# Shared expert's down projection in front of the routed experts' loop instead of behind it

**Trace summary.** The page is one execution under the profiler, slowest core; times in us unless marked ns, Lnnn a source line. Parts: engine busy times, 40 slices in busy tenths (PEclk is TensorE's granted clock), DMA queues, the critical chain, the costliest instruction groups (busy, mean ns, idle before and its releaser), DMA issues.

```text
span 1916.3 us, 19662 instructions
## 1 busy us (share of the span) xinstructions
PE 1790.5 (93%) x7359; PEld 1130.1 (59%) x7359; DVE 472.9 (25%) x1124; ACT 309.0 (16%) x511; POOL 153.9 (8%) x249
## 2 busy tenths in 40 slices
PE   6999999999799999999979899986989999999996
PEld 4868777686585444444467555554868444444464
DVE  3224131432530000000044334453123000000015
ACT  3120111101220111111024222211041111111103
POOL 0100000000011010000121200010002000000020
PEclk8999999999899999999989899987989999999997
DMA  9867473845615999998452300012530899999831
GB/s 354 320 207 243 149 252 106 297 148 187 236 45 209 352 335 340 336 331 299 156 194 67 93 1 1 1 56 91 201 133 11 327 333 336 331 335 340 294 126 45
DMA packets 190896, 393.60 MB, mean 205 GB/s; under 512 B 9725, under 2 KB 56741, under 8 KB 190702
## 3 DMA queue, kind: packets, MB, share of 16 engines
q1 hardware_dynamic: 161300, 325.32, 48.6%
q0 software_dynamic: 16832, 50.60, 6.9%
q10 hardware_dynamic: 12698, 16.75, 2.6%
HBM read 355.08 MB, written 37.50 MB: 205 GB/s over the span
## 4 chain that ended last, share of the span: by engine, by line
PE 89%; DVE 5%; ACT 3%; issue 2%; DMA 1%; SPq 0%; ACTq 0%; DVEq 0%
PE PS L372 83%; PE PS L673 1%; DVE xT L1626 1%; PE PS L700 1%; ACT arena L976 1%; PE PS L406 1%; PE PS L867 1%; ACT shape_tables_sb L976 1%; PE PS L616 1%; DVE rs L1332 1%; DMA arena<-x_sample 0%; DVE arena L1717 0%; DVE arena L1607 0%; PE PS L947 0%; DVE hT L1335 0%
## 5 line engine op out<-in xcount | busy, mean ns | idle before, releaser
L372 PE MATMUL PS<-wring,arena 128*128 128x512 f32 (+1 forms) x1792 | 688.3, 567 | 4.4 <-ACT arena L976 2.6
L372 PEld LDWEIGHTS PS<-wring,arena 128*128 128x128 f32 (+1 forms) x1792 | 295.5, 180 | 350.3 <-issue 346.3
L372 PE MATMUL PS<-hT,wring 128*128 128x260 f32 (+1 forms) x1696 | 382.5, 388 | 12.9 <-ACT hT L1021 12.2
L372 PEld LDWEIGHTS PS<-hT,wring 128*128 128x128 f32 (+1 forms) x1696 | 323.3, 192 | 68.8 <-issue 16.4
L976 ACT ACTIVATE arena<-PS 128x1024 f32<-128x1024 f32 (+7 forms) x123 | 106.2, 892 | 558.8 <-PE PS L372 510.4
L372 PE MATMUL PS<-arena,wring 128*128 128x260 f32 (+1 forms) x704 | 164.4, 392 | 14.8 <-issue 7.1
L372 PEld LDWEIGHTS PS<-arena,wring 128*128 128x128 f32 (+1 forms) x704 | 131.8, 190 | 49.3 <-issue 14.3
L1586 DVE TENSOR_TENSOR arena<-arena,PS 128x512 f32<-128x512 f32 x32 | 22.0, 688 | 553.2 <-PE PS L372 553.2
L372 PE MATMUL PS<-arena 1*128 1x256 f32 (+5 forms) x480 | 117.6, 440 | 4.0 <-issue 2.2
L372 PEld LDWEIGHTS PS<-arena 128*128 128x128 f32 (+1 forms) x480 | 71.7, 205 | 40.8 <-issue 23.4
L1111 ACT ACTIVATE arena<-PS 128x512 f32<-128x512 f32 x32 | 19.1, 598 | 408.7 <-PE PS L372 408.7
(11 more groups left out here) (245 smaller groups left out, 1183.1 us busy)
## 6 DMA issues: line engine op xcount, KB each, us to landing
wring<-moe_w_gate SPq DMA_DIRECT2D x32, 2048.0 KB, 9.0
wring<-moe_w_up SPq DMA_DIRECT2D x32, 2048.0 KB, 10.0
wring<-moe_w_down SPq DMA_DIRECT2D x32, 2048.0 KB, 10.1
wring<-w_ada SPq DMA_DIRECT2D x24, 2048.0 KB, 13.8
wring<-ret_w_in SPq DMA_DIRECT2D x16, 1024.0 KB, 8.9
y_rows<-arena POOLq DMA_DIRECT2D x32, 512.0 KB, 8.2
wring<-state_ret SPq DMA_DIRECT2D x8, 1024.0 KB, 8.0
out_state_s<-wring ACTq DMA_DIRECT2D x8, 1024.0 KB, 10.2
```

The lines of the kernel that those rows point to most:

```text
L372: return pe.matmul(out, lhsT=lhsT, rhs=rhs, start=start, stop=stop)
```

**Starting point.**

| what | value |
|---|---|
| time, median of 3 runs | 1923.77 us (1920.23 to 1926.03) |
| profiled execution, its own time | 1917.86 us |
| its span | 1916.3 us |
| granted TensorE clock, mean | 0.96 |
| TensorE matmuls busy | 1790.5 us (93%) |
| VectorE, ScalarE, GpSimd busy | 25%, 16%, 8% |
| DMA | 393.60 MB, mean 205 GB/s |
| down projection of the shared expert on the chain, first and second layer | 28.33 us from 949.30, 28.33 us from 1844.29 |

**Task.**

```python
def moe_ffn(h, router_w, router_bias, w_gate, w_up, w_down, ws_gate, ws_up, ws_down):
    t = h.reshape(B * S, D)
    ...                                   # gates: top 2 experts of the best group, normalised
    hid = jax.nn.silu(jnp.einsum('td,edf->tef', t, w_gate)) * jnp.einsum('td,edf->tef', t, w_up)
    hid = hid * gates.astype(hid.dtype)[..., None]
    routed = jnp.einsum('tef,efd->td', hid, w_down)
    shared = (jax.nn.silu(t @ ws_gate) * (t @ ws_up)) @ ws_down
    return (routed + shared).reshape(B, S, D)

# in run_trunk, for each of the two layers:
        h = modulate(rmsnorm(x, P['norm_ffn_g'][l]), sh2, sc2)
        x = x + g2[:, None, :] * moe_ffn(h, ...)
```

**Change tried.** The load of the shared down weights, its eight groups of matmuls and the eight residual additions stand in front of the experts' loop. The two combines that were interleaved with the residuals stand alone behind the loop. Since one load fewer is made behind the loop, the ring slots of the gathered rows shift by two, and the waits in front of the next loads change: the first load behind the first layer's loop waits for the first weighting, the fourth for the last combine, and GpSimd's page loads for the last combine too.

```diff
@@ y_pair
-            w = W[:, (L[l]["base"] + i - 1) % 6, :]
+            w = W[:, (L[l]["base"] + i + 1) % 6, :]
             return w[:, 0:D], w[:, D:2 * D]
@@ TensorE, moe(l)
                 used(("wsg", l))
                 used(("wsu", l))
-
+                w = w3(load(("wsd", l), [(lambda w: w3(w, FT, D), ktile(A["shared_w_down"][l]))]), FT, D)
+                pe.wait_ge(s["shT_ready"], FT)
+                for t in range(DT):
+                    project(("sd", l, t), "dve", [w[:, k, t * P:(t + 1) * P] for k in range(FT)],
+                            [shT[:, k, :, :] for k in range(FT)])
+                used(("wsd", l))
 
                 base = len(loads) % 6
...
                 pe.wait_ge(s["yout_ready"], turns * 2 + 2)
 
-                w = w3(load(("wsd", l), [(lambda w: w3(w, FT, D), ktile(A["shared_w_down"][l]))]), FT, D)
-                pe.wait_ge(s["shT_ready"], FT)
-                for t in range(DT):
-                    project(("sd", l, t), "dve", [w[:, k, t * P:(t + 1) * P] for k in range(FT)],
-                            [shT[:, k, :, :] for k in range(FT)])
-                used(("wsd", l))
@@ VectorE, moe(l)
                     settled("sh")
                     dve.sem_inc(s["shT_ready"], 1)
+                gate = 48 * l + 40
+                for t in range(DT):
+                    residual(("sd", l, t), t, gate)
+                dve.wait_ge(x_updated, xup[0])
                 psX = PS[:, 4, :]
...
                 dve.wait_ge(s["w_used"], turns * 6 + 7)
-                gate = 48 * l + 40
...
-                for t in range(DT):
-                    residual(("sd", l, t), t, gate)
-                    if t in (4, 6):
-                        combine(t // 2 - 2)
-                dve.wait_ge(x_updated, xup[0])
+                for i in range(2):
+                    combine(i)
                 for i in range(5):
                     add_back(l, i, gate)
                     if i + 2 < 5:
                         combine(i + 2)
@@ GpSimd
             moe(0)
             pool.wait_ge(s_pt, 16)
+            pool.wait_ge(L[0]["comb_ready"], 5)
             for b in range(NS):
@@ SyncE
                 free_slot(k)
-                if k == L[0]["prior"] + 1:
+                if k == L[0]["prior"]:
+                    sp.wait_ge(L[0]["first_weighted"], 1)
+                if k == L[0]["prior"] + 3:
                     sp.wait_ge(L[0]["comb_ready"], 5)
```

**Effect.** Change in run time: +1.6%.

The changed kernel takes 1954.35 us (median of 4 runs, 1949.59 to 1955.84) against 1923.4 us before (median of 4 runs, 1920.23 to 1926.03): 1.57% slower, ratio 1.0157, 95% interval 1.0133 to 1.0181, or +31 us. The profiled execution took 1953.19 us.

A forecast was written before the change was run, and what follows sets the result against it. TensorE was taken to bound the kernel (93% of the span), but behind the experts' loop the projection also covers gathers. Fronts +59, tails -24, loads +2 gave +37 us: 1960 us predicted, range 1948 to 1970.

The forecast's parts named there:

- The front has no wait to fill: In front of the experts' loop: the moved projection costs 28.33 us plus about 1.2 us hand-over, 29.5 us a layer.
- Behind the loop the projection is cover: Behind the experts' loop: the projection hides the expert-row gathers; without it that chain stands open, the norm starting near 981.
- The size of the tail: Behind the loop: some 2 us a gather, eight in by about 972.6, then some 8 us more; 12 us earlier a layer.
- second case: Behind the loop: gathers land as fast as issued, add-backs set the end, about 13.5 us a layer earlier; sum +32 us.
- the +37 us: Whole kernel, likeliest sum: 59 us for both fronts, less 24 for both tails, plus 2 for the first layer's loads.
- its norm at 981: First layer's tail: without the projection the norm would start near 981, 12 us earlier than 993.09.
- Loads beside the gathers: First layer's tail: next weights' loads, about 3.3 MB, go out beside later gathers and may take 2 us or more back.
- The strongest way to a faster kernel: Both tails shrink by 28.3 us, the projection fills 2.3 us fronts, attention saves some 5 us: about 1914 us; faster 0.03.

**Why the prediction was right, and where its sizes were off.**

The main cause. In each layer the 28.3 us down projection moved from a place where 14.6 us of it were covered to a place where none of it is. In front of the experts' loop TensorE had waited for only 1 us between the up projection and the first block, so the projection lengthened that stage by 29.4 us. Behind the loop it had run while the last block was stored and gathered; without it the tail, from the last expert matmul's end to the next norm's first matmul, shrank by only 12.6 us in the first layer and 13.5 us in the second. That is +32.8 us by the traces, and +31 us measured (1954.35 against 1923.4 us). With the projection left out altogether (and the shared expert's part of the output with it) the old order takes 1892.93 us and the new one 1897.9 us: the same work costs 29 us in the old place (1922.19 - 1892.93) and 56 us in the new one (1954.35 - 1897.9).

- The front has no wait to fill, so the projection costs its length and one more hand-over there, 29.5 us a layer. Right: 29.5 and 29.4 us by the two traces, 28.3 of them matmuls. The granted clock is 1.00 in the new stretch (590 to 620), and the matmuls take 28.31 us there against 28.33 behind the loop, so the projection runs no slower in front.

- Behind the loop the projection is cover, and without it the gather chain stands open and sets the end. Right: with the projection left out of the old order the tail was still 31.2 us, with half of it 31.9 us, with all of it 44.9 us. These three lengths fit a tail that is the longer of two paths: the projection with the add-backs behind it, or the store and the gathers with the same add-backs behind them. The second path is there in any case, so some 14 us of projection are free behind the loop, and what exceeds them is paid nearly in full (13.0 us for the second 14.0).

- The size of the tail was off. The prediction took 2 us for each gather, from the landing of the first and the third, and let the eighth set the end: 12 us saved a layer, less 2 us in the first for contention, so 22 in all. Measured: 12.6 + 13.5 = 26.1 us. In the second layer the gathers after the first pair land faster than that. ScalarE's weightings in that tail show it (start, us, instruction, idle before it and what ended it):

```profile
1901.85 1.15 ACT L1136 ACTIVATE arena<-arena 128x1024 f32<-128x1024 f32 x1 [9.15 <-DMA arena<-y_rows,didx]
1905.93 1.15 ACT L1136 ACTIVATE arena<-arena 128x1024 f32<-128x1024 f32 x1 [2.93 <-DMA arena<-y_rows,didx]
1908.74 1.15 ACT L1136 ACTIVATE arena<-wring,arena 128x1024 f32<-128x1024 f32 x1 [1.66 <-DMA wring<-y_rows,didx]
1911.29 1.15 ACT L1136 ACTIVATE arena<-wring,arena 128x1024 f32<-128x1024 f32 x1 [1.40 <-DMA wring<-y_rows,didx]
1914.49 1.15 ACT L1136 ACTIVATE arena<-wring,arena 8x1024 f32<-8x1024 f32 x1 [2.05 <-PE PS L740]
```

  The first, third, fifth and seventh gather land 4.1, 2.8 and 2.6 us apart, so about 1.3 us each at the end, not 2. From the second combine at 1907.51 to the end of the add-backs the chain is VectorE alone, and the last weighting waits for TensorE's turn, no longer for a transfer. So the add-backs set the end in the second layer; the prediction had that as its second case, with a sum of +32 us, and the measured +31 us is nearer to it than to the +37 us that it took as the likeliest.

  In the first layer the eighth gather did set the end, as the prediction had it (chain of waits in the first tail after: start us, us, what):

```profile
989.27 8.97 DMA wring<-y_rows,didx
...
998.33 1.28 DVE arena L1609
999.62 2.08 DVE xT L1625 x8
```

  It landed at 998.24, 13.6 us after the first gather could be weighted (984.68), which is the predicted 2 us a gather. That agreement is luck: here the next weights were loaded beside the gathers, and without such loads, in the second layer, the later gathers took 1.3 us. The prediction's slow gathers and its price for the loads were together too much: by its norm at 981 the first tail would take 32.8 us (from 948.20), or 34.8 with its 2 us for contention, and it took 32.3.

- Loads beside the gathers take some of the first tail back. Right in kind, and near the 2 us set for it: the first tail after is 0.9 us longer than the second (32.3 against 31.4 us), and with the projection left out of both orders it is 2.2 us longer with the early loads than without them (33.4 against 31.2 us). The timeline of the first tail after shows the two kinds of transfer side by side:

```profile
984.68 1.15 ACT L1136 ACTIVATE arena<-arena 128x1024 f32<-128x1024 f32 x1 [9.13 <-DMA arena<-y_rows,didx]
...
985.85 0.39 SPq L1947 DMA_DIRECT2D wring<-mla_w_dkv  x1
986.29 0.58 SPq L1947 DMA_DIRECT2D wring<-mla_w_dq  x1
...
995.88 1.15 ACT L1136 ACTIVATE arena<-wring,arena 128x1024 f32<-128x1024 f32 x1 [2.49 <-DMA wring<-y_rows,didx]
...
998.33 1.28 DVE L1609 SCALAR_TENSOR_TENSOR arena<-wring,arena 128x1024 f32<-128x1024 f32 x1 [0.65 <-DMA wring<-y_rows,didx]
```

  The fourth combine still waits 0.65 us for its gather in this tail; in the second tail the same combine waited only for VectorE. The seventh gather could be weighted 11.2 us after the first here (984.68 to 995.88), and 9.4 us after it in the second tail (1901.85 to 1911.29). With the projection left out of both orders it was 12.4 us in the first tail beside the early loads (957.34 to 969.76) and 9.3 us without them (957.03 to 966.30). The Trainium skill, "DMA: Bandwidth & Descriptors", section "Issuing engines are not separate DMA queues", says that transfers started by different engines run on the same 16 DMA engines and interleave; the trace agrees: beside loads that SyncE starts, GpSimd's seventh gather came in 1.8 us later than in the second tail, with 0.82 of the DMA engines' time taken against 0.42. What the loads cost, 0.9 to 2.2 us, is read from single traces; the measured times are too close to settle it (1897.9 and 1892.93 us, with intervals that overlap).

- The strongest way to a faster kernel was that both tails shrink by the whole 28.3 us, the projection fills the 2.3 us between the first block's turning and the first expert matmul, and earlier loads spare the attention stage some waits. It did not come so: the tails shrank by less than half of that. The gap in front of the first expert matmul is still 2.35 us (1537.13 to 1539.48). The attention stage was not shorter by anything clear of its spread: with the loads of the change it took 499.9 us, and 498.8 with the projection left out; with the loads and waits of before it took 494.6 us in the one trace of before, and 501.0 with only the second layer changed, 500.9 with the projection split, and 501.0 with it left out. So the 5.3 us that this stage is longer in the pair of traces are not the change's doing. The profiled execution of before was itself a quick one, 1917.86 us at a median of 1923.77.

**What to carry to other kernels.**

Work of the bounding engine that depends on nothing nearby costs least where that engine would otherwise wait for a chain of other engines' latencies: store, gather, weight, combine. Before moving it, read two numbers: how long the engine waits at the new place (here 1 us), and how long the tail becomes when the work is gone, which is not the tail minus the work (here 31 us, not 17). Cover saturates: half of this projection hid the gathers as well as the whole of it, so only the part up to the latency is free there.

A row of a GpSimd gather ends when its issue ends, so read its landing from who waits for it. Here the row says 0.97 us at 1897.51, and ScalarE could start on the data at 1901.85, 4.3 us after the gather's start. The Trainium skill, "Perfetto Trace Analysis", section "DMA Instruction — SWDGE (GPSIMD)", states the same: such a row ends with the descriptors' generation, not with the data; the trace agrees by those 4.3 us.

**What was not expected of the hardware.**

The same short matmuls ran at different granted clocks from execution to execution, just after TensorE had stood still. The first sixteen matmuls of the first layer's loop follow a wait of 1.29 us in every trace. They took 8.80 us in the trace of before and 7.11 us after: the granted clock at their start was 0.55 before (594.33 to 597), near the lower of its two levels of 1.2 and 2.4 GHz, and 1.00 after (622.33 to 625). That is the whole -1.7 us of the first loop in the table. With the projection split they took 8.80 us again, and 7.11 us in the other three experiments.

In the sample attention 128 matmuls of 32 x 256 come in two groups of 64. They took 3.66 and 5.13 us before, at granted clocks of 1.00 and 0.70, and 5.26 and 6.48 us after, at 0.69 and 0.56. Their median was 379 ns before and 634 ns after, 631 or 634 ns in three of the four experiments, and 380 ns in the fourth, though nothing of the change is near. What decided it in each execution was not tried; in these two places it makes 1.7 and 2.9 us between two traces that no part of the change should be credited with.
